# The last attention unit's closing on VectorE in blocks of 128 columns, and the last four tiles' squares on ScalarE with later outputs

## What was changed

For the last unit alone the products, sum, squares and final scaling move from GpSimd to VectorE; the sum and the squares go in four instructions of 128 columns, and the sum of squares is taken by the accumulator of the same instruction, so that the separate reduction falls away. The reciprocal root stays on GpSimd. For tiles 12 to 15 the square with sum goes to ScalarE, one round later than `x2`, and `out` with its store comes five rounds later in place of one. `sq3_last` is the same instruction on the same engine as `sq3`, with a semaphore of its own.

```diff
@@ plan
         if half:
-            p.later(0, ("x2", t), ("sq4", t), ("eps4", t), ("rstd4", t))
+            p.later(0, ("x2", t))
+            p.later(0 if t < 12 else 1, ("sq4" if t < 12 else "sq4_last", t), ("eps4", t), ("rstd4", t))
             if t + NX < 16:
                 p.later(0, ("load_x2", t + NX))
-            p.later(1, ("out", t), ("store", t))
+            p.later(1 if t < 12 else 5, ("out", t), ("store", t))
+
+    def close_last(u):
+        urgent.extend((kind, u) for kind in ("end_c2", "end_a", "end_sum", "end_sq", "end_eps", "end_rstd", "end_on"))
+        waiting[u] = (False, o_t, (u,), ())
+        p.later(0, lambda: turns.insert(0, waiting[u]))
@@ VectorE
+        elif kind == "end_c2":
+            dve.wait_ge(*done("recip", key))
+            dve.tensor_scalar(out=m.c2[key % 2][:], in0=m.rs[key % 2][:, 4:8], scalar1=m.neglam[:], scalar2=None,
+                              op0=ALU.mult).then_inc(sem["end_c2"], 1)
+        elif kind == "end_a":
+            dve.wait_ge(*done("o_t", key - 1))
+            dve.wait_ge(*done("on", key - 1))
+            dve.tensor_tensor(out=m.OT, in0=m.OACC[key % 2][:, 0:4, 0:128],
+                              in1=m.rs[key % 2][:, 0:4].unsqueeze(2).to_broadcast([128, 4, 128]), op=ALU.mult).then_inc(sem["end_a"], 1)
+        elif kind == "end_sum":
+            dve.wait_ge(*done("end_c2", key))
+            dve.wait_ge(*done("end_a", key))
+            for sb in range(4):
+                ins = dve.scalar_tensor_tensor(out=m.OT[:, sb, :], in0=m.OACC[key % 2][:, 4 + sb, 0:128], scalar=m.c2[key % 2][:, sb:sb + 1],
+                                               in1=m.OT[:, sb, :], op0=ALU.mult, op1=ALU.add)
+            ins.then_inc(sem["end_sum"], 1)
+        elif kind == "end_sq":
+            dve.wait_ge(*done("end_sum", key))
+            for sb in range(4):
+                ins = dve.scalar_tensor_tensor(out=m.ON[:, sb, :], in0=m.OT[:, sb, :], scalar=1.0 / 128.0, in1=m.OT[:, sb, :], op0=ALU.mult,
+                                               op1=ALU.mult, accum_out=m.ssq[key % 2][:, sb:sb + 1])
+            ins.then_inc(sem["end_sq"], 1)
+        elif kind == "end_eps":   # VectorE: vsq = ssq + EPS, behind end_sq
+        ...
+        elif kind == "end_on":
+            dve.wait_ge(*done("end_rstd", key))
+            dve.tensor_tensor(out=m.ON, in0=m.OT, in1=m.rsd[key % 2][:].unsqueeze(2).to_broadcast([128, 4, 128]),
+                              op=ALU.mult).then_inc(sem["end_on"], 1)
@@ ScalarE
+        elif kind == "sq4_last":
+            t = key
+            act.wait_ge(*done("x2", t))
+            act.activation(out=m.X[t % NX].bitcast(BF16)[:, 0:D], in_=m.GP[t % NGP], func=AF.Square, scale=1.0 / 32.0,
+                           accum_out=m.ss4[:, t:t + 1]).then_inc(sem["sq4_last"], 1)
@@ GpSimd: "end_rstd" is "o_rstd" behind "end_eps"; eps3 and eps4 wait for the "_last" steps from tile 12 on
```

More of the change, by code:

```diff
@@ L92 @@
 FIRST_OTHER = next(i for i, t in enumerate(TILES) if not t["own"])
+LAST = len(UNITS) - 1
 UNIT_END = {UNITS[g["unit"]]: g["end"] for g in GROUPS if g["final"]}
@@ L386, in y_last @@
         if half:
-            for kind in ("sq3", "eps3", "rstd3"):
+            for kind in ("sq3_last", "eps3", "rstd3"):
                 p.add(kind, t)
@@ L399, in pp @@
         if half:
-            p.later(0, ("x2", t), ("sq4", t), ("eps4", t), ("rstd4", t))
+            p.later(0, ("x2", t))
+            p.later(0 if t < 12 else 1, ("sq4" if t < 12 else "sq4_last", t), ("eps4", t), ("rstd4", t))
             if t + NX < 16:
                 p.later(0, ("load_x2", t + NX))
-            p.later(1, ("out", t), ("store", t))
+            p.later(1 if t < 12 else 5, ("out", t), ("store", t))
[3 more added lines that the diff above has]
+        p.later(0, lambda: turns.insert(0, waiting[u]))
     def close(u):
+        if u == LAST:
+            return close_last(u)
         waiting[u] = (False, o_t, (u,), ())
@@ L908, in tensor_program @@
         elif kind == "o_t":
-            pe.wait_ge(*done("on", key))
+            pe.wait_ge(*done("end_on" if key == LAST else "on", key))
             for sb in range(4):
@@ L1140, in vector_program @@
             dve.reciprocal(out=m.rs[key % 2][:], in_=m.OACC[key % 2][:, :, 128]).then_inc(sem["recip"], 1)
+        elif kind == "end_c2":
[21 more added lines that the diff above has]
+        elif kind == "end_eps":
+            dve.wait_ge(*done("end_sq", key))
+            dve.tensor_scalar(out=m.vsq[key % 2][:], in0=m.ssq[key % 2][:], scalar1=EPS, scalar2=None,
+                              op0=ALU.add).then_inc(sem["end_eps"], 1)
+        elif kind == "end_on":
+            dve.wait_ge(*done("end_rstd", key))
+            dve.tensor_tensor(out=m.ON, in0=m.OT, in1=m.rsd[key % 2][:].unsqueeze(2).to_broadcast([128, 4, 128]),
+                              op=ALU.mult).then_inc(sem["end_on"], 1)
         elif kind == "o_ss":
@@ L1336, in scalar_program @@
                            scale=0.5).then_inc(sem["tanh_pg"], 1)
-        elif kind == "sq3":
+        elif kind in ("sq3", "sq3_last"):
             t = key
@@ L1343, in scalar_program @@
             act.activation(out=m.X1N[t % 2], in_=m.X[t % NX], func=AF.Square, scale=1.0 / 32.0,
-                           accum_out=m.ss3[:, t:t + 1]).then_inc(sem["sq3"], 1)
+                           accum_out=m.ss3[:, t:t + 1]).then_inc(sem[kind], 1)
 def pool_program(pool, m, p, st, ld):
@@ L1454, in pool_program @@
                                op=ALU.pow).then_inc(sem["o_rstd"], 1)
+        elif kind == "end_rstd":
+            pool.wait_ge(*done("end_eps", key))
+            pool.tensor_tensor(out=m.rsd[key % 2][:], in0=m.vsq[key % 2][:], in1=m.mhalf[:].to_broadcast([128, 4]),
+                               op=ALU.pow).then_inc(sem["end_rstd"], 1)
         elif kind == "on":
@@ L1478, in pool_program @@
             ss, v = (m.ss3, m.v3) if n == "3" else (m.ss4, m.v4)
-            pool.wait_ge(*done("sq" + n, t))
+            pool.wait_ge(*done("sq" + n + ("" if t < 12 else "_last"), t))
             pool.tensor_scalar(out=v[:, t:t + 1], in0=ss[:, t:t + 1], scalar1=1.0, scalar2=EPS, op0=ALU.mult,
```

## What the kernel has to compute

```python
h = rmsnorm(x); z = h @ W_in          # q, k, v, gate_attn, B, C, h_conv, gate_conv
o_A = (softmax(q1 k1^T*s + bias) - lam * softmax(q2 k2^T*s + bias)) @ v
o_A = rmsnorm(o_A over the 128 columns of a head) * (1 - lambda_init) * silu(gate_attn)
o_B = B * conv3(C * h_conv) * silu(gate_conv)
x = x + concat(o_A, o_B) @ W_out
x = x + sigmoid(rmsnorm(x) @ W_g) * (p @ W_p)
return rmsnorm(x)                      # float32, (4, 4096, 1024)
```

## The kernel as it stood

| | before |
|---|---|
| time, median of 3 (lowest to highest) | 909.06 us (908.62 to 911.63) |
| profiled execution: its time; span of the slowest core | 909.24 us; 908.2 us (cores 901.4 to 908.2) |
| busy share: PE, DVE, ACT, POOL | 86%, 48%, 57%, 29% |
| last product of the last unit's attention ends | 851.4 us |
| span from there to the end | 56.8 us |
| granted TensorE clock 853.5 to 862.3; 874.0 to 877.6; 878.0 to 893.4 us | 0.52; 0.50; 1.00 of full speed |
| `pg` of tiles 12 to 15 and their `pp`, first start to last end | 874.07 to 893.30 us |
| starts of `out` (L1258) of tiles 12 to 15 | 885.29, 891.59, 897.89, 904.20 us |
| store of 512 KB, issue to landing, median | 2.6 us |

### Its profile

One profiled execution on the slowest core, in us unless ns is written; L12 is line 12 of the kernel. 1 busy time (PEld: TensorE's weight loads), 2 busy tenths in 40 slices (PEclk: granted clock), 3 DMA queues, 4 the chain that ended last, 5 costly groups with the idle time before them and its releaser, 6 DMA issues.

```text
span 908.2 us, 17765 instructions; the slowest of 8 cores (901.4 to 908.2 us)
## 1 busy us (share of the span) xinstructions
PE 783.0 (86%) x6150; PEld 415.4 (46%) x6150; DVE 436.4 (48%) x650; ACT 521.0 (57%) x612; POOL 267.1 (29%) x354
## 2 busy tenths in 40 slices
PE   2789989999998979999989898998899789988563
PEld 1334434565554545555444454444554455444221
DVE  2537432334225656446567564356324723454267
ACT  3325428776665657666444467755875597655231
POOL 2436633241102123210353453032403231240420
PEclk9989999999999999999999999999999999999877
DMA  8553345331430002220000265313111310222012
GB/s 212 143 139 93 82 105 131 94 80 24 75 67 1 1 1 48 94 48 1 2 1 1 48 89 121 71 59 105 48 24 59 105 48 13 71 67 86 0 36 104
DMA packets 46836, 58.94 MB, mean 65 GB/s; under 512 B 35488, under 2 KB 35616, under 8 KB 45472
## 3 DMA queue, kind: packets, MB, share of 16 engines
q1 hardware_dynamic: 43728, 43.14, 16.8%
q0 software_dynamic: 2880, 14.16, 9.3%
q10 hardware_dynamic: 144, 0.52, 0.2%
HBM read 55.19 MB, written 8.39 MB: 70 GB/s over the span
## 4 chain that ended last, share of the span: by engine, by line
PE 68%; DVE 13%; issue 7%; ACT 5%; DMA 4%; POOL 2%; DVEq 0%; SPq 0%; ACTq 0%; POOLq 0%
PE psR L775 26%; PE psA L903 15%; PE psS L879 7%; PE psS L775 6%; PE psR L780 6%; ACT ZONE L1325 4%; PE psS L877 3%; DMA ZONE<-x 2%; DVE HT L1240 2%; DMA ZONE<-w_in 1%; DVE ZONE L1123 1%; PE psR L966 1%; DVE SGA L1151 1%; DVE ZONE L1200 1%; PE psR L911 1%
## 5 line engine op out<-in xcount | busy, mean ns | idle before, releaser
L1325 ACT ACTIVATE ZONE<-psS,bias 128x1024 bf16<-128x1024 f32 (+3 forms) x284 | 284.5, 1058 | 119.0 <-PE psS L881 118.6
L903 PEld LDWEIGHTS psA<-VA,ZONE 128*128 128x128 bf16 x3034 | 188.0, 98 | 44.3 <-issue 8.6
L903 PE MATMUL psA<-VA,ZONE 128*128 128x129 bf16 x3034 | 207.7, 221 | 0.1
L775 PE MATMUL psR<-HT,WB 128*128 128x512 bf16 x536 | 131.0, 388 | 14.4 <-DVE ZONE L1090 10.0
L879 PE MATMUL psS<-QT,KT 64*128 64x512 bf16 (+3 forms) x396 | 125.7, 374 | 10.8 <-ACT ZONE L1325 9.8
L881 PE MATMUL psS<-QT,KT 64*128 64x512 bf16 (+3 forms) x396 | 126.2, 375 | 0.0
L775 PEld LDWEIGHTS psR<-HT,WB 128*128 128x128 bf16 x536 | 48.0, 99 | 86.9 <-issue 40.4
L1325 ACT ACTIVATE ZONE<-psS,negM 128x1024 bf16<-128x1024 f32 x48 | 50.8, 1110 | 31.1 <-PE psS L881 31.1
L775 PE MATMUL psR<-HT 128*128 128x512 bf16 x208 | 49.1, 379 | 13.5 <-DVE HT L1240 13.5
L879 PEld LDWEIGHTS psS<-QT,KT 64*128 64x128 bf16 x396 | 26.8, 93 | 73.2 <-issue 60.4
L1325 ACT ACTIVATE ZONE<-psS,bias_own 128x1024 bf16<-128x1024 f32 x48 | 50.9, 1111 | 13.3 <-PE psS L881 13.1
(11 more groups left out here) (174 smaller groups left out, 1115.8 us busy)
## 6 DMA issues: line engine op xcount, KB each, us to landing
ZONE<-x SPq DMA_DIRECT2D x32, 512.0 KB, 4.8
y<-HT SPq DMA_DIRECT2D x16, 512.0 KB, 2.6
WB<-w_in POOLq DMA_DIRECT2D x6, 1024.0 KB, 9.6
KT<-x SPq DMA_DIRECT2D x8, 512.0 KB, 3.5
VA<-x SPq DMA_DIRECT2D x8, 512.0 KB, 3.5
HT<-w_g POOLq DMA_DIRECT2D x1, 2048.0 KB, 15.9
ZONE<-w_in POOLq DMA_DIRECT2D x1, 1024.0 KB, 12.6
MIXC<-w_in POOLq DMA_DIRECT2D x1, 1024.0 KB, 15.6
```

Of the source, the lines that this page charges most:

```text
L775: ins = pe.matmul(bank, lhsT=lhs(c), rhs=rhs(c), start=(c == 0), stop=(c == 7))
L903: ins = pe.matmul(m.psA[bk][:, col * 129:col * 129 + 129], lhsT=m.ET[e][:, j * 512 + sb * 128:j * 512 + (sb + 1) * 128], rhs=m.VA[:, t["h" ...
L1325: act.activation(out=dst.rearrange("p (j q) -> p j q", j=2)[:, :, s0:s1], in_=scores, func=AF.Exp, bias=bias, scale=1.0).then_inc(sem["exp ...
```

## On the chip

New time over old: 0.9887, so faster.

| | before | after |
|---|---|---|
| time, median of 6 runs each | 909.02 us | 899.15 us (898.34 over the five that the ratio counts) |
| ratio, 95% interval | | 0.9887 (0.9868 to 0.9906) |
| profiled execution: span of the slowest core | 908.2 us (core 5) | 898.9 us (core 2) |
| reciprocals' end to the transposes | 8.92 us | 6.00 us |
| transposes to the first gate product | 11.71 us | 11.35 us |

A forecast was written before the change was run, and what follows sets the result against it. Not TensorE but two serial stretches, the last unit's closing and the last four tiles on VectorE, were taken to set the end; 909.06 - 3.4 (closing) - 5.6 (tail) = 900.1 us, range 897.6 to 902.8.

The forecast's parts named there:

- two serial stretches: Behind the last attention product: the last unit's closing with TensorE idle, and the last four tiles; they set the kernel's end.
- The closing's saving: Last unit's closing, from 853.44 to the transposes at 862.36: 8.9 us would shrink to 5.5, saving 3.4 us.
- the chain on VectorE: Last unit's closing moved to VectorE: passes, blocks, c2, epsilon, root and hand-overs together 5.5 us.
- the small steps and hand-overs: In the closing: c2, epsilon and about 0.1 us at each hand-over, counted within the 5.5 us.
- The 128-column blocks of the sum: In the closing on VectorE: 0.28 us per block, one starting every 0.2 us, 0.9 us for the sum.
- The accumulating squares: In the closing on VectorE: the squares with accumulator reads take 1.2 us.
- a whole pass: In the closing on VectorE: each of two 512-column passes costs about 0.68 us.
- The tail's saving: Last four tiles: about 4.0 us of VectorE per tile, last output to 899.9 instead of 905.5, saving 5.6 us.
- the store: In the tail: tile 15 waits a little for tile 12's later store, moving the last tanh from 893.02 to 893.4.
- the chain from the last tanh to the end: Tile 15's gating, x2, square, root and output: from the last tanh at 893.4 to the last output's end at 899.9.
- The rival: Products behind the closing: TensorE's clock stays at 0.50 to the end, doubling 15.3 us; about 915 us, slower given 0.02.
- the shorter idle stretch: TensorE's idle time before the first product: shortening it could spare part of its half-speed 3.6 us (against 1.9); not counted.

## Looking back

### Why the prediction was right, and where a term was off

Forecast were 900.1 us (897.6 to 902.8), with 3.4 us from the closing and 5.6 from the tail. Measured were 899.15 us against 909.02 (898.34 over the five executions that the ratio counts), ratio 0.9887 (0.9868 to 0.9906), that is 8.5 to 12.0 us less. The mechanism came out as forecast, two serial stretches that both get shorter; the sizes of both were off.

**The main cause** is the last four tiles. Before, VectorE made each tile's square (1.23 us), then stood still 1.15 us until the reciprocal root came back from GpSimd, and only then wrote the tile's output; a tile took 6.3 us, while TensorE could deliver its products in 4.3. The change runs the next tile's work in that gap and has the square made on ScalarE. Outputs then start 4.32 us apart, at TensorE's pace, and the stretch from the first gate product to the last output's end falls from 31.41 to 25.24 us, two thirds of what the stretches gain together (6.17 of 9.45 us). The rest is mostly the closing of the last attention unit, 8.92 us on GpSimd and 6.00 on VectorE.

**Order before engine.** The forecast took both halves of the tail's change as one sum. The runs split them. With the new closing and the squares moved to ScalarE but the outputs as early as before, the kernel took 905.26 us, and with the new closing alone 905.10: the move by itself brings nothing in the time and 0.09 us a tile in the trace (6.21 us apart in place of 6.30), since VectorE then waits 2.40 us for each root in place of working 1.23 and waiting 1.15. With the new closing, the outputs late and the squares left on VectorE it took 902.31 us, tiles 5.07 us apart. From the first gate product to the last output's end the median over the eight cores is 31.35 us with the new closing alone, 27.73 with the outputs late too and 25.25 with the squares moved as well. So the order is worth 3.6 us of the tail, and the move 2.5 more, but only behind it; of these 2.5, 0.86 us is a wait of VectorE for the last root, which a stretched step on GpSimd held back. The Trainium skill, "Perfetto Trace Analysis", section Optimizing Scalar/DVE Operations, says that offloading to ScalarE may make sense if VectorE is saturated; by the trace it wasn't: it was busy 11.77 us of 15.4 in that stretch before, with a wait in every tile, and there the offload alone gained nothing in the time.

**The closing's saving was over-estimated.** The forecast had the chain on VectorE at 5.5 us and its saving at 3.4; the traces show 6.00 and 2.92. The term that was mis-sized most is the small steps and hand-overs: the forecast's 5.5 us left 1.0 for them beside the passes and the root, and they took 1.53, of which 0.23 and 0.17 are the small product and the epsilon, 0.29 is issue time behind the small product, and the other seven hand-overs took 0.11 to 0.14 each. The 128-column blocks of the sum were put at 0.28 us each with a start every 0.2 us; they took 0.34 and started every 0.26 (1.14 us for four, forecast 0.9). The accumulating squares were cheaper than forecast, 0.93 us against 1.2. The length of a whole pass came out (0.69 us for 512 columns), and so did that of a block of squares (0.29 us, estimate 0.28). The Trainium skill, "VectorE: DVE Perf Modes", section on the TRN2 errata, gives an fp32 tensor-tensor add of N columns (N + 151)/0.96 ns. The trace agrees at 512 columns (0.69 us). Worked out for 128 columns it is an estimate of 291 ns: the blocks of squares agree (0.29 us), the blocks of the sum, whose scalar is read from another tile, do not (0.34 us).

**Most of the closing's gain is the engine.** With VectorE doing whole 512-column passes in place of the blocks, the closing took 6.70 us; GpSimd's took 8.92 and the blocks' 6.00. So 2.2 us come from the engine, with its shorter passes and hand-overs, and 0.7 from fusing. The Trainium skill, "GPSIMD Engine Reference", section 3.1, has a two-input fp32 add on GpSimd 1.96 times slower at 2048 columns; at 512 columns the ratio here is 1.26/0.69 = 1.8 for the sum and 1.04/0.69 = 1.5 for the broadcast products.

**The tail's saving was under-estimated**, 5.6 us forecast and 6.17 measured. The mis-sized term is the store: the forecast let tile 15's tanh wait for tile 12's later store and put the last tanh 0.4 us later. The wait is there on tile 15's first half, but the second half's tanh still begins as its product ends, 18.84 us after the first gate product (18.95 before): no cost. That is 0.5 of the 0.6 us; the chain from the last tanh to the end was forecast at 6.5 us and took 6.40.

**The two misses cancel** (-0.5 and +0.6), and that they do is luck. Another 0.36 us, which the forecast didn't have, came between transposes and first gate product. The two parts are serial, and their gains add: with the new closing alone the kernel took 905.10 us and with the new tail alone 903.75, against 908.73.

**The rival**, products at half clock to the end, did not occur: the first gate product ran at 0.51 (3.57 us) and all others at 1.00, as before. Nor did the shorter idle stretch spare any of those 3.57 us, on any of the eight cores. The place where the clock rises does vary from core to core, and why stays open. In the kernel before, two cores took 3.44 and 3.46 us for that product; with VectorE's closing in whole passes, seven cores took 3.19 to 3.47. The rival's mechanism showed at a small scale: on the eighth core of that run the granted clock was still 0.50 in the 1.6 us behind the first gate product, and the stretch to the last output's end took 26.48 us where the others took 24.8 to 25.1. One core of the run with the new closing alone was late in the same way (32.19 us, the others 31.0 to 31.5).

### What to carry to other kernels

In a tail that cycles over tiles, first look for an engine standing still between two steps of the same tile, and put the next tile's work into that gap; here moving work off that engine gained time only after that. Compare the period of each engine per tile: here 6.3 us on VectorE with its wait, 5.1 with the wait filled, and 4.3 on TensorE as the floor. A chain that is serial anyway belongs on the engine with the shortest pass, hand-overs included, and fusing two passes into blocks can pay even when each block carries its fixed cost: here it took 0.7 us off a closing of 6.7.

### What the runs showed of the hardware

- A GpSimd step on one column (`v<-ss`) takes 0.19 us in most places, but 1.09 us when it started 0.24 us into a 1024-column VectorE pass of the output, with the squares on VectorE, and 1.19 us beside the 1024-column pass that scales a tile by its root in the kernel before. In each such case it ended 0.05 or 0.06 us after the VectorE pass, which had both its tensors in SBUF. Beside a VectorE pass of 512 columns with one input from PSUM it took 0.19 us (at 885.07 and 889.45 in the changed kernel). The Trainium skill, "Perfetto Trace Analysis", section Optimizing Scalar/DVE Operations, says that the two engines share an SBUF read port; these rows fit that, but no run isolates it.
- Blocks of 128 columns with a scalar read from another tile (`c2`) take 0.34 us and start every 0.26 us, those with a constant scalar and an accumulator take 0.29 and start every 0.21 us. Which of the differences makes it wasn't tried.
- From the transposes' start to VectorE's gate multiplication passed 1.61 us with GpSimd's closing and 1.28 us with VectorE's, with the same instructions between, on all eight cores of both kernels within 0.02 us. This is most of the 0.36 us above. The chain of the kernel before shows 0.40 us there as issue time. The cause stays open.
